# First queries and keys of the second layer from rows that are scaled but not yet normalised

### Which function is being tuned?

```python
def layer_norm(x, g, b):
    mu = jnp.mean(xf, axis=-1, keepdims=True)
    var = jnp.mean(jnp.square(xf - mu), axis=-1, keepdims=True)
    y = (xf - mu) * lax.rsqrt(var + LN_EPS) * g + b
...
def branch_b(h, w_in, w_out):
    z = h @ w_in                       # 2048 x 8192
    q, k, v, gate = jnp.split(z, [B_WIDTH, 2 * B_WIDTH, 3 * B_WIDTH], axis=-1)
    o = stick_breaking_attention(q, k, v)
    return (o * jax.nn.silu(gate)) @ w_out
...
for i in range(2):
    y = branch_a(h, ...) if i == 0 else branch_b(h, ...)
    h = layer_norm(DEEPNORM_ALPHA * h + y, ln_g[i], ln_b[i])
```

### What was edited?

- While layer one's output projection runs, each finished tile of `h` is multiplied by its gain and split at once into `x_hi_all` and `x_lo_all`, without mean and deviation. These tiles have rows of 274: the last two columns hold the gain and the bias of the feature.
- The first queries and keys are made from these tiles. The two extra columns give, for every output column, the sum of weight times gain and of weight times bias. Afterwards `q = rstd * (acc - mean * fold0) + fold1` is formed (`folds`, `unfold`).
- The two statistics matmuls, over whole rows, stand behind tile 1 of queries and keys. The spin matmuls, the matmuls on halves of the tokens and the one that spreads the reciprocal root are gone.
- Centring and scaling run on VectorE during queries and keys; gain and bias are applied on ScalarE twice, to `x_hi` and to `h`. The normalised tiles overwrite the scaled ones in the same memory (`step_done`). The values wait for them in pairs (`x_pairs`).
- Weight splits ahead into the memory of `x_hi` and `x_lo` are gone. The split of the second half of `P_B + 1` comes after the first pair of rows on VectorE, that of the second half of `P_B + 2` behind the unfolding and the last pair; the splits of the gate's halves move behind the caps and behind the softplus parts.

```diff
+XW = T + 2
...
             def queries_and_keys_0():
+                pe.wait_ge(gb_lo, 1)
...
-                            cols, banks = ((SEQ_COLS, acc), (ALL, k_acc_0))[pair]
+                            cols, banks = ((slice(META, T + 2), acc), (slice(0, T + 2), k_acc_0))[pair]
...
+                        if kt == 1:
+                            statistics()
...
+            def statistics():
+                pe.wait_ge(c_summed, KT)
+                mm(mean_rows, mean_w[:], ln["c_sum"], start=True, stop=True)
+                pe.wait_ge(sq_summed, KT)
+                mm(sq_rows, mean_w[:], ln["sq_sum"], start=True, stop=True).then_inc(mean_ready, 1)
...
+            def scaled_hi(t):
+                A(x_hi_all[:, t, 0:T], h[:, t, :], ACT.Identity, scale=ln_gb[:, 0, t:t + 1]).then_inc(x_hi_ready, 1)
...
+            def normal(n):
+                step_done(act, n)
+                act.wait_ge(normed, n + 1)
+                for t in (2 * n, 2 * n + 1):
+                    gain, bias = (ln_gb[:, m, t:t + 1] for m in range(2))
+                    A(x_hi[:, t, :], h[:, t, :], ACT.Identity, bias=bias, scale=gain).then_inc(x_hi_ready, 1)
+                    act.wait_ge(x_hi_ready, X_A + KT + t + 1)
+                    A(h[:, t, :], h[:, t, :], ACT.Identity, bias=bias, scale=gain).then_inc(h_offset, 1)
...
+            for n in range(6):
+                normal(n)
+                if n in (2, 4):
+                    split_hi(P_B + 2, (n - 2) // 2)
+            for n in range(4):
+                folds(n, (acc + k_acc_0)[n], (SEQ, T)[n // 2], (B_SCALE, 1.0)[n // 2])
+            normal(6)
             for u in range(2):
+                act.wait_ge(folds_scaled, u + 1)
+                A(b["q"][:, u, :], b["w"][:, u * SEQ:(u + 1) * SEQ], ACT.Identity, bias=fold[:, u, 1:2], scale=-B_SCALE)                     .then_inc(tile_free[u], 1)
...
+            normal(7)
...
+            def unfold(n, o, width, dst):
+                dve.wait_ge(folded, 2 * n + 2)
+                V.scalar_tensor_tensor(dst, ln["mu"][:, T - width:T], fold[:, n, 0:1], o[:, 0:width], ALU.mult,
+                                       ALU.subtract).then_inc(unfolded, 1)
+                dve.wait_ge(unfolded, n + 1)
+                V.tensor_tensor(dst, dst, ln["rstd"][:, T - width:T], ALU.mult).then_inc(folds_scaled, 1)
...
+            both_rows(0)
+            split_lo(P_B + 1, 1)
+            both_rows(1)
+            both_rows(2)
+            rest(0)
+            both_rows(3)
+            rest(1)
+            both_rows(4)
+            rest(2)
+            split_lo(P_B + 2, 0)
+            both_rows(5)
+            rest(3)
+            both_rows(6)
+            for m in range(2):
+                unfold(m, acc[m], SEQ, b["w"][:, m * SEQ:(m + 1) * SEQ])
+            for m in range(2):
+                unfold(2 + m, k_acc_0[m], T, b["sp"][:, m * T:(m + 1) * T])
+            both_rows(7)
+            split_lo(P_B + 2, 1)
+            for n in range(4, KT // 2):
                 rest(n)
```

More of the change, by code:

```diff
@@ L86, in trunk @@
         h = sb("h", [128, KT, T])
-        x_hi = sb("x_hi", [128, KT, T], f32r)
-        x_lo = sb("x_lo", [128, KT, T], f32r)
+        x_hi_all = sb("x_hi", [128, KT, XW], f32r)
+        x_lo_all = sb("x_lo", [128, KT, XW], f32r)
+        x_hi, x_lo = (x.rearrange("p a b -> p (a b)")[:, 0:KT * T].rearrange("p (a b) -> p a b", b=T)
+                      for x in (x_hi_all, x_lo_all))
         og_hi = sb("og_hi", [128, KT, T], f32r)
@@ L135, in trunk @@
         ln = carve([("skip", (3400,)), ("shift", (T,)), ("pair", (T,)), ("c_sum", (T,)), ("sq_sum", (T,)), ("sq", (2, T)),
[L136 to L139, removed]
+                    ("mu", (T,)), ("m2", (T,)), ("var", (T,)), ("rstd", (T,)), ("tmp", (T,))])
         b = carve([("q", (2, SEQ)), ("kT", (2 * T,)), ("vT", (2 * T,)), ("V", (2, 256)), ("V_last", (128,)),
@@ L145, in trunk @@
         stats = small.rearrange("p a b -> p (a b)")[:, 0:2]
+        fold = small.rearrange("p a b -> p (a b)")[:, 8:16].rearrange("p (a b) -> p a b", b=2)
         bank = [ctx.enter_context(nc.psum_tensor(f"bank{n}", [128, 512], f32)) for n in range(8)]
@@ L155, in trunk @@
         v_acc = bank[2:4]
[L157 to L162, removed]
+        mean_rows, sq_rows = bank[2][:, 0:T], bank[3][:, 0:T]
+        B_SLOTS = (0, 2, 1, 3)
         def split_views(P, half, layer_b=False):
@@ L168, in split_views @@
                 at = B_SLOTS[at]
[L169 to L172, removed]
             return w_hi[:, at, :, :], w_lo[:, at, :, :]
@@ L181, in trunk @@
         v_acc_0 = (bank[4], bank[7])
-        spin_bank = bank[7]
         raw_loaded = [sem(f"raw_loaded{s}") for s in range(RAW_SLOTS)]
@@ L209, in trunk @@
         prepared_rows, rstd_ready, rows_centred = sem("prepared_rows"), sem("rstd_ready"), sem("rows_centred")
-        first_step, mu_copied = sem("first_step"), sem("mu_copied")
+        x_used, mu_copied, gb_hi, gb_lo = sem("x_used"), sem("mu_copied"), sem("gb_hi"), sem("gb_lo")
+        folded, folds_scaled = sem("folded"), sem("folds_scaled")
+        unfolded = sem("unfolded")
         z_ready, z_capped, sp_abs, sp_exp, sp_ln = sem("z_ready"), sem("z_capped"), sem("sp_abs"), sem("sp_exp"), sem("sp_ln")
@@ L302, in project @@
             def project(P, m_hi, m_lo, cols, x_from=None, between=None, token_major=False, late=None,
-                        banks=None, free_at=None, early=None, layer_b=False):
+                        banks=None, free_at=None, early=None, layer_b=False, x_pairs=None):
                 for half in range(2):
@@ L322, in project @@
                             pe.wait_ge(tile_free[u], P if free_at is None else free_at)
+                        if x_pairs and u == 0 and kt % 2 == 0:
+                            pe.wait_ge(x_lo_ready, x_pairs + kt // 2 + 1)
                         if x_from and u == 0 and kt in x_from[1]:
@@ L542, in _ @@
             project(P_B - 2, og_hi, og_lo, ALL)
[L544 to L553, removed]
-            project(P_B - 1, og_hi, og_lo, ALL)
[L556 to L577, removed]
+            project(P_B - 1, og_hi, og_lo, ALL)
             def scores_b(i):
@@ L631, in attend_b @@
                 mm(o_b[:, :, B_Q2:SEQ], b["V_last"], last, start=False, stop=True).then_inc(pv_done, 2)
+            def statistics():
[3 more added lines that the diff above has]
+                mm(sq_rows, mean_w[:], ln["sq_sum"], start=True, stop=True).then_inc(mean_ready, 1)
             def queries_and_keys_0():
+                pe.wait_ge(consts_ready, 4)
+                pe.wait_ge(o_read, O_A)
+                pe.wait_ge(pt_copied, PT_A)
+                pe.wait_ge(gb_lo, 1)
                 for half in range(2):
@@ L645, in queries_and_keys_0 @@
                                 tiles.append((banks[u][:, 0:cols.stop - cols.start], hi_part[:, k, part],
-                                              lo_part[:, k, part], x_hi[:, kt, cols], x_lo[:, kt, cols]))
+                                              lo_part[:, k, part], x_hi_all[:, kt, cols], x_lo_all[:, kt, cols], u))
                         if k == 0:
@@ L649, in queries_and_keys_0 @@
                         if kt == 0:
-                            for u in range(2):
+                            tiles = [tiles[0], tiles[2], tiles[3], tiles[1]]
+                        pe.wait_ge(x_lo_ready, X_A + kt + 1)
+                        for n, (o, whi, wlo, xh, xl, u) in enumerate(tiles):
+                            if kt == 0 and n % 3 == 0:
                                 pe.wait_ge(tile_free[u], P_B)
[L652 to L663, removed]
+                            mm(o, whi, xh, start=(kt == 0), stop=False)
+                            mm(o, whi, xl, start=False, stop=False)
+                            last = mm(o, wlo, xh, start=False, stop=(kt == KT - 1))
                             if kt == KT - 1:
-                                last.then_inc(tile_full[n % 2], 1)
+                                last.then_inc(tile_full[u], 1)
                             if kt == HALF - 1 and n % 2:
                                 last.then_inc(half_used, 1)
-                            elif kt < HALF - 1 and n == 1:
-                                last.then_inc(first_step, 1)
+                            elif kt % 2 and kt < KT - 1 and n == 3:
+                                last.then_inc(x_used, 1)
+                        if kt == 1:
+                            statistics()
             def body_b(i):
@@ L678, in body_b @@
                 project(P + 2, x_hi, x_lo, ALL, between=lambda: scores_b(i),
-                        banks=v_acc_0 if isinstance(i, int) else None, layer_b=True)
+                        banks=v_acc_0 if isinstance(i, int) else None, layer_b=True,
+                        x_pairs=X_A + KT if isinstance(i, int) else None)
                 def mid():
@@ L762, in _ @@
                     .then_inc(sums_ready, 1)
```

(162 more changed lines are left out.)

2 lines of the change are left out of this document (removed).

### What does the profiler show before the change?

The page is one execution under the profiler, slowest core; times in us unless marked ns, Lnnn a source line. Parts: engine busy times, 40 slices in busy tenths (PEclk is TensorE's granted clock), DMA queues, the critical chain, the costliest instruction groups (busy, mean ns, idle before and its releaser), DMA issues.

```text
span 902.7 us, 17891 instructions
## 1 busy us (share of the span) xinstructions
PE 893.0 (99%) x7182; PEld 861.6 (95%) x7182; DVE 551.5 (61%) x752; ACT 430.4 (48%) x685; POOL 56.4 (6%) x85
## 2 busy tenths in 40 slices
PE   9999999999999999999999999999999999999997
PEld 9999999999999999899999999999999999988886
DVE  6577667666755767785646464555646355545546
ACT  6556455645555344385454443535444444435421
POOL 1322112312200000000000000000000000000000
PEclk9999999999999999999999999999999999999999
DMA  9676465546442555425353434444453534454622
GB/s 351 232 236 180 154 209 134 156 160 190 131 155 114 187 187 191 183 69 211 142 187 139 180 145 169 156 147 178 139 186 139 186 144 165 156 218 156 233 93 94
DMA packets 25256, 153.06 MB, mean 170 GB/s; under 512 B 3410, under 2 KB 3938, under 8 KB 8708
## 3 DMA queue, kind: packets, MB, share of 16 engines
q1 hardware_dynamic: 21600, 142.19, 43.1%
q0 software_dynamic: 2896, 7.70, 4.5%
q10 hardware_dynamic: 724, 2.66, 0.8%
HBM read 150.36 MB, written 2.18 MB: 169 GB/s over the span
## 4 chain that ended last, share of the span: by engine, by line
PE 96%; DMA 1%; DVE 1%; SPq 1%; ACT 0%; issue 0%; DVEq 0%
PE bank L336 72%; PE bank L716 10%; PE bank L495 2%; PE bank L453 2%; DMA work<-chunks 1%; PE bank L661 1%; PE bank L660 1%; PE bank L663 1%; PE bank L628 1%; PE bank L587 1%; PE bank L601 1%; PE bank L470 1%; PE bank L629 0%; PE bank L588 0%; PE bank L471 0%; PE bank L702 0%
## 5 line engine op out<-in xcount | busy, mean ns | idle before, releaser
L336 PE MATMUL bank<-x_hi,w_hi 128*128 128x272 f32 (+1 forms) x1472 | 425.1, 289 | 0.0
L336 PE MATMUL bank<-x_hi,w_lo 128*128 128x272 f32 (+1 forms) x1472 | 421.5, 286 | 0.0
L336 PE MATMUL bank<-x_lo,w_hi 128*128 128x272 f32 (+1 forms) x1472 | 421.4, 286 | 0.0
L1078 DVE TENSOR_TENSOR w_lo<-raw,w_hi 128x2048 fp32r<-128x2048 f32 x126 | 291.0, 2313 | 209.8 <-ACT w_hi L795 177.3
L795 ACT ACTIVATE w_hi<-raw 128x2048 fp32r<-128x2048 f32 x114 | 218.0, 1913 | 156.9 <-PE bank L336 104.5
L336 PEld LDWEIGHTS bank<-x_hi,w_hi 128*128 128x128 f32 x1472 | 277.4, 188 | 0.9 <-issue 0.2
L336 PEld LDWEIGHTS bank<-x_hi,w_lo 128*128 128x128 f32 x1472 | 277.4, 188 | 0.0
L336 PEld LDWEIGHTS bank<-x_lo,w_hi 128*128 128x128 f32 x1472 | 277.1, 188 | 0.0
L336 PE MATMUL bank<-og_hi,w_hi 128*128 128x272 f32 x240 | 70.1, 292 | 0.0
L336 PE MATMUL bank<-og_hi,w_lo 128*128 128x272 f32 x240 | 69.4, 289 | 0.0
L336 PE MATMUL bank<-og_lo,w_hi 128*128 128x272 f32 x240 | 69.1, 288 | 0.0
(11 more groups left out here) (247 smaller groups left out, 1008.4 us busy)
## 6 DMA issues: line engine op xcount, KB each, us to landing
raw<-chunks SPq DMA_DIRECT2D x128, 1024.0 KB, 4.8
work<-bias_table POOLq DMA_DIRECT2D x8, 512.0 KB, 5.7
work<-chunks SPq DMA_DIRECT2D x4, 512.0 KB, 12.6
work<-bias_table POOLq DMA_DIRECT2D x8, 256.0 KB, 6.9
work<-ln_rows ACTq DMA_DIRECT2D x1, 2048.0 KB, 6.9
out<-work SPq DMA_DIRECT2D x8, 256.0 KB, 2.4
h<-xT SPq DMA_DIRECT2D x2, 544.0 KB, 9.2
raw<-chunks SPq DMA_DIRECT2D x4, 256.0 KB, 4.9
```

What stands on the lines that cost most here:

```text
L336: last = mm(o, l, r, start=(kt == 0 and n == 0), stop=(kt == KT - 1 and n == 2))
L1078: V.tensor_tensor(lo_part, raw[:, half, :, :], hi_part.bitcast(f32), ALU.subtract) \
```

### How long did it take before?

| | |
|---|---|
| median of 3 runs | 903.99 us (903.72 to 904.41) |
| the profiled execution's own time | 904.42 us |
| its span | 902.7 us |
| PE busy | 893.0 us (99%) |
| DVE busy | 551.5 us (61%) |
| ACT busy | 430.4 us (48%) |
| PE share of the chain of waits | 96% |
| granted TensorE clock, mean | 0.998 |

### Did it help?

The edit hardly moved the run time (+0.16%).

The changed kernel takes 905.19 us (median of 20 runs), the kernel before 904.05 us beside it: ratio 1.0016, 95% interval 1.0009 to 1.0023. It is 1.1 us slower, where 2.2 us faster was forecast. The profiled execution took 905.07 us with a span of 903.4 us (before 904.42 and 902.7).

What follows compares the result with a forecast made beforehand. TensorE was taken to bound the kernel nearly everywhere except between the layers. An early start gaining 4.7 us, less about 2.6 us in two short waits, left 2.1 us gained: 901.8 us, range 900.2 to 903.3.

Steps and rivals of the forecast that it cites:

- Queries and keys start at once and gain 4.7 us by the time the values start: Between the layers: queries and keys start at about 376.1 and end near 401 instead of 405.7, 4.7 us gained.
- The values' second half starts 35.1 us after the first query matmul: Layer two's values: second half put at 411.2, where it was 413.27, with the first query matmul at about 376.1.
- The short waits before the values' second half cost 2.6 us: Behind queries and keys: two short TensorE waits give back about 2.6 us, leaving 2.1 us gained.
- The gate's splits come late but before their halves: Gate of layer two: its weight splits run late but precede the halves that need them; no size given.
- The strongest way to the other side: VectorE's queue late, key and gate splits miss turns, four or five waits outweigh the gain: about 906.5 us; slower, chance 0.06.

### Why was the prediction wrong?

It forecast 901.8 us (900.2 to 903.3) and a gain; measured were 905.19 us. The main cause of the outcome is that VectorE and ScalarE run late once queries and keys start early. Against the kernel before with the same memory layout (901.06 us) the changed kernel gains 5.0 us at the start and loses 9.0 us until the second body of layer two: 4.4 before the values' second half, 1.5 at half the clock behind it, and 3.1 at the end of the gate. The last piece is shown by a run: with one weight split for the next keys (float32 weights into a high part on ScalarE and a low part on VectorE) moved behind the gate's work in both queues, and nothing else, the changed kernel took 902.11 us instead of 905.19. It would have been slower still by about 3 us without an effect of the memory layout that I hadn't seen at all.

- *Queries and keys start at once and gain 4.7 us by the time the values start.* Right. Measured: 5.0 us, from 29.8 to 24.7 us between the last matmul of layer one and the first of the values.
- *The values' second half starts 35.1 us after the first query matmul.* It started after 36.5 us. ScalarE's passes that normalise in pairs came every 0.58 us on average, not the 0.46 us that I took from the row of two in a stream: the second pass over a tile waits for the first and started 0.64 us after it, the others followed after 0.52 us. So ScalarE came at 402.7 us to the columns of sums with which VectorE turns the raw queries and keys into normalised ones (it unfolds them), 3.7 us after TensorE had finished the keys, and VectorE idled 3.1 us before it could unfold.
- *The short waits before the values' second half cost 2.6 us.* This term was too small: they cost 1.7 and 2.3 us, and the second half started 4.4 us later behind the first value matmul than in the kernel with the same memory layout. Then TensorE ran at half the clock for 3.3 us. The profile grants 0.50 in that stretch, which is 1.2 of 2.4 GHz, after 11.86 us in which TensorE was busy for 7.92 us, and the steps of 272 columns are 0.226 us. The Trainium skill, "TensorE: Matmul & The Clock Gate", section "Wait — 56ns, not 53.3ns?", says that a cold step is exactly the columns divided by 1.2 GHz; for 272 columns that is an estimate of 227 ns. The trace agrees. By its figure for the fast clock, the columns by 2.4 GHz and 2.5 ns, the estimate is 116 ns. This case measures 126 ns, so there the measurement stands. I hadn't forecast the slow clock, but on its own it cost no time: with filler matmuls that kept the clock at 1.00 the kernel took 905.12 us, since TensorE then waited 1.1 us for VectorE's copy of the values and 0.5 us longer at the gate's end.
- *The gate's splits come late but before their halves.* True, and this is where the prediction failed: I stopped at the question of whether weights are there in time, and put at nothing what the late splits do to whatever stands behind them. Late splits free the slots for raw weights late, so the raw weights for the next keys could be split only from 429.85 us, where the kernel before did it at 426.73, and the copies and exponentials behind this split, urgent ones, wait too. TensorE lost 1.28 us for one copy and 1.65 us for the gate. The order of this split and the gate's work was the same in the kernel before, and cost nothing there. The Trainium skill, "Perfetto Trace Analysis", section "Tensor Engine Instruction (MATMUL, LD_WEIGHTS)", says of ScalarE and VectorE that they are strict FIFO. The trace agrees: the exponentials start at 431.67 us, right behind that split, with their inputs ready since about 426.
- *The strongest way to the other side: VectorE's queue runs late and four or five short waits cost more than the start gains, about 906.5 us.* In kind this is what happened, four waits of 6.9 us together, though no split missed its own turn. I gave 0.06 to a time slower by over 0.2%.
- *Left out: the wider rows move `x_lo` against `x_hi`.* The kernel before with only the allocation of 274 columns took 901.06 us, 3.0 us less. With 128 bytes in front of all these tiles nothing changed (904.11 us); with 128 bytes between each high and low part it took 900.21 us.

The sum, from the kernel before with the wider allocation: 901.06, less 5.0 for the start, and 9.0 lost until the second body, gives 905.1; measured 905.19. Of the 9.0 us, 3.1 go with the order of the queues. The rest, next to 6 us, is the unfolding and the late rows with the slow clock behind them, and it eats the 5.0 us of the start: with the queues put right the kernel still took 1.05 us more than the allocation alone. The trace places this rest, but no run has removed it whole. The change to the order of work has thus lost time as built, and the allocation that came with it has hidden most of that. Moving the values' weight split ahead of the unfolding took 1.3 us off (903.91 us); that and the better queue order were not tried together.

### What carries over to other kernels?

When work moves late on an engine with an in-order queue, check not only its own deadline but who stands behind it, above all behind an instruction that waits for a transfer: put prefetching splits behind the urgent small copies. Before a gain or a loss is put down to a reordering, run the old kernel with the new allocation alone. A slow clock behind a wait is worth removing only if the next wait doesn't end at a fixed time on another engine.

### What did the runs show of the hardware that I had not expected?

The pace of a full stream of fp32r matmuls depends, by under 1%, on the distance in memory between the high and the low part that TensorE reads in turn. With the two parts 17,408 bytes apart 624 matmuls of the output projection took 79.02 us, at 17,536 bytes 78.32 us, 1.1 ns less for each. The whole kernel took 900.21 us with both pairs of tiles so moved apart, beside 904.34 us without. Moving all tiles by 128 bytes and keeping the distance changed nothing. Two distances were tried, so whether a power of two in the distance matters (17,408 is 17 times 1,024), or something else, stays open, as does whether VectorE's or ScalarE's traffic has a part in it.
